# Expert rows: the order of the first batches, eight rows decoded first, a sixteenth buffer, and the place of VectorE's jump

**Trace summary.** One profiled execution on the slowest core, in us unless ns is written; L12 is line 12 of the kernel. 1 busy time (PEld: TensorE's weight loads), 2 busy tenths in 40 slices (PEclk: granted clock), 3 DMA queues, 4 the chain that ended last, 5 costly groups with the idle time before them and its releaser, 6 DMA issues.

```text
span 2648.7 us, 33024 instructions
## 1 busy us (share of the span) xinstructions
PE 2497.1 (94%) x12272; PEld 1967.9 (74%) x12272; DVE 2005.1 (76%) x2976; ACT 1247.6 (47%) x1268; POOL 284.9 (11%) x302
## 2 busy tenths in 40 slices
PE   9999999999999999999999999999999987878787
PEld 8899999898888888888888887888895543333332
DVE  5766655765989898989889895456657877878875
ACT  2554332464778787787877782125522111111011
POOL 0000000000000000000000000000003343333331
PEclk9999999998999999999999999999999999899899
DMA  8454554543999999999999996431759999999997
GB/s 248 143 198 142 182 178 141 158 144 128 345 370 391 370 382 375 375 381 376 380 371 388 369 383 212 151 94 48 232 189 361 421 421 421 421 422 421 421 422 311
DMA packets 339053, 787.23 MB, mean 297 GB/s; under 512 B 24320, under 2 KB 154496, under 8 KB 305920
## 3 DMA queue, kind: packets, MB, share of 16 engines
q1 hardware_dynamic: 298352, 504.46, 54.1%
q0 software_dynamic: 39456, 277.89, 25.7%
q10 hardware_dynamic: 1136, 3.43, 0.3%
HBM read 778.39 MB, written 7.34 MB: 297 GB/s over the span
## 4 chain that ended last, share of the span: by engine, by line
PE 77%; DMA 14%; DVE 4%; issue 3%; ACT 2%; POOL 0%; ACTq 0%; DVEq 0%; POOLq 0%
DMA dense_weights<-in_peer_rows,work 12%; PE banks L829 12%; PE banks L831 12%; PE banks L830 12%; PE banks L627 6%; PE banks L695 5%; PE banks L1270 5%; PE banks L649 4%; PE banks L650 4%; PE banks L653 4%; PE banks L1233 2%; PE banks L559 1%; PE banks L940 1%; DMA squares<-in_peer_rows,work 1%; DVE work L2832 1%
## 5 line engine op out<-in xcount | busy, mean ns | idle before, releaser
L2408 DVE TENSOR_TENSOR weight_tiles_low<-weight_tiles,weight_tiles_high 128x2048 fp32r<-128x2048 f32 x335 | 763.1, 2289 | 91.9 <-ACT weight_tiles_high L1785 89.6
L1785 ACT ACTIVATE weight_tiles_high<-weight_tiles 128x2048 fp32r<-128x2048 f32 x332 | 636.5, 1919 | 182.9 <-DMA weight_tiles<-in_moe_w_down 68.2
L1270 PE MATMUL banks<-dense_weights,work 128*128 128x512 f32 x952 | 462.1, 639 | 108.6 <-DVE work L2832 106.7
L1270 PEld LDWEIGHTS banks<-dense_weights,work 128*128 128x128 f32 x952 | 188.8, 204 | 370.2 <-issue 217.7
L829 PE MATMUL banks<-weight_tiles_high,gathered_parts 128*128 128x512 f32 x896 | 352.6, 393 | 1.1 <-DVE gathered_parts L2419 1.1
L831 PE MATMUL banks<-weight_tiles_high,gathered_parts 128*128 128x512 f32 x896 | 349.3, 390 | 0.0
L830 PE MATMUL banks<-weight_tiles_low,gathered_parts 128*128 128x512 f32 x896 | 348.7, 389 | 0.0
L2822 DVE CUSTOM_DVE_ANT_0 dense_weights<-dense_weights,banks 128x1024 f32<-128x1024 f32 x238 | 285.6, 1219 | 70.3 <-DMA dense_weights<-in_peer_rows,work 69.3
L1530 POOL DMA_INDIRECT dense_weights<-in_peer_rows,work x238 | 224.5, 943 | 700.5 <-DVE work L2799 328.5
L1992 ACT ACTIVATE work<-work,small 128x2 f32<-128x2 f32 x129 | 38.2, 296 | 537.9 <-DVE work L2822 537.6
L2071 DVE TENSOR_TENSOR weight_tiles_low<-weight_tiles,weight_tiles_high 128x2048 fp32r<-128x2048 f32 x85 | 194.1, 2290 | 126.2 <-ACT weight_tiles_high L1551 126.0
(11 more groups left out here) (452 smaller groups left out, 3801.7 us busy)
## 6 DMA issues: line engine op xcount, KB each, us to landing
weight_tiles<-in_moe_w_gate SPq DMA_DIRECT2D x112, 1024.0 KB, 6.5
weight_tiles<-in_moe_w_up SPq DMA_DIRECT2D x112, 1024.0 KB, 6.5
weight_tiles<-in_moe_w_down SPq DMA_DIRECT2D x112, 1024.0 KB, 5.4
weight_tiles<-in_w_in SPq DMA_DIRECT2D x38, 1024.0 KB, 5.9
weight_tiles<-in_w_xkv SPq DMA_DIRECT2D x16, 1024.0 KB, 5.4
weight_tiles<-in_ffn_w_gate SPq DMA_DIRECT2D x11, 1024.0 KB, 5.3
weight_tiles<-in_ffn_w_up SPq DMA_DIRECT2D x11, 1024.0 KB, 5.3
weight_tiles<-in_ffn_w_down SPq DMA_DIRECT2D x11, 1024.0 KB, 4.9
```

Of the source, the lines that this page charges most:

```text
L1270: mm = pe.matmul(halves[half], diag[(first + j) % 8], pair_row(first + j)[:, 1, half * 512:(half + 1) * 512], start=False, stop=end and j ...
L1785: act.activation(high_tile(j), raw_tile(j), ACT.Copy).then_inc(g.high, 1)
L2408: dve.tensor_tensor(low_tile(j), raw_tile(j), high_tile(j).bitcast(F32), ALU.subtract).then_inc(g.split, 1)
```

**Old kernel.**

- median of 3 runs: 2646.86 us (2646.41 to 2647.07)
- the profiled execution: 2650.44 us, its span 2648.7 us
- PE busy: 2497.1 us (94%)
- DVE busy: 2005.1 us (76%)
- ACT busy: 1247.6 us (47%)
- POOL busy: 284.9 us (11%)
- first gather issued: about 1978 us
- GB/s in slices of 66 us, from 1920 us on: 189 361 421 421 421 421 422 421 421 422 311
- share of the chain that ended last: PE 77%, DMA 14%, DVE 4%, issue 3%, ACT 2%

**Computes.**

```python
def peer(h, w_q, sub_keys, expert_u, expert_v):
    """Product-key expert retrieval over N = n_keys^2 single-neuron experts. h: (B,S,D)."""
    B, S, D = h.shape
    nb = (B * S) // PEER_TOKEN_BLOCK
    keys32 = sub_keys.astype(jnp.float32)

    def block_fn(hb):
        tb = hb.shape[0]
        q = jnp.einsum("td,de->te", hb, w_q).astype(jnp.float32).reshape(tb, PEER_HEADS, 2, PEER_HALF)
        scores = jnp.einsum("thpc,hpnc->thpn", q, keys32)
        s_top, i_top = lax.top_k(scores, PEER_TOPK)
        cand = (s_top[:, :, 0, :, None] + s_top[:, :, 1, None, :]).reshape(tb, PEER_HEADS, PEER_TOPK * PEER_TOPK)
        cand_idx = (i_top[:, :, 0, :, None] * PEER_N_KEYS + i_top[:, :, 1, None, :]).reshape(tb, PEER_HEADS, PEER_TOPK * PEER_TOPK)
        best, pos = lax.top_k(cand, PEER_TOPK)
        idx = jnp.take_along_axis(cand_idx, pos, axis=-1).reshape(tb, PEER_HEADS * PEER_TOPK)
        gate = jax.nn.softmax(best, axis=-1).reshape(tb, PEER_HEADS * PEER_TOPK)
        u = jnp.take(expert_u, idx, axis=0)
        act = jax.nn.gelu(jnp.einsum("tkd,td->tk", u, hb).astype(jnp.float32), approximate=False)
        vv = jnp.take(expert_v, idx, axis=0)
        return jnp.einsum("tk,tkd->td", (gate * act).astype(hb.dtype), vv)

    out = lax.map(block_fn, h.reshape(nb, PEER_TOKEN_BLOCK, D))
    return out.reshape(B, S, D)
```

**Patch.** In the stage of the expert rows: VectorE first decodes eight rows of the first unit from the eight best keys of each half (`early_rows`), then all 16 of the unit. The first batch's products and mix come ahead of the second unit's scores on all three engines, and the queries of heads 2 and 3 are spread between the first unit's mixes. From the second unit on a query is made three units ahead in place of four. A row buffer of its own (`spare_row`) is the sixteenth; the buffers on the query weights join the rotation at other rows. The first unit's query is computed with the two halves inside the loop over k. At the end of the first block VectorE's conditional jump now stands before the last additions instead of behind them; both ways contain these additions, and the common one ends with an unconditional jump.

```diff
 X_HIGH_AT, XE_AT = 48, 80
 HE_AT, Y_AT, HID_AT, O_HIGH_AT = 5456, 7680, 0, 4096
 PAIR_ROWS = 2
-ROW_BUFS = 15
+ROW_BUFS = 16
+EARLY = 8
 HEAD_BATCHES = TOPK // PAIR_ROWS
 BLOCK_BATCHES = SLOTS // PAIR_ROWS
 UNITS = 2 * PHEADS
...
 LATE = 4
 BATCH_SLOTS = [(PAIR_ROWS * n, PAIR_ROWS) for n in range(TB * BLOCK_BATCHES - 1)] + [(TB * SLOTS - 2, 1), (TB * SLOTS - 1, 1)]
 N_BATCHES = len(BATCH_SLOTS)
-QUERY_AHEAD = 4
-BUF_JOINS = {11 + i: (i + 1) * TOPK + 4 for i in range(4)}
+QUERY_AHEAD = 3
+BUF_JOINS = {9: 10, 10: 20, 11: 28, 12: 44, 13: 60, 14: 76}
 
 
 def row_buffers():
...
         half_ones = sb("half_ones", [P, P])
         tri = sb("tri", [P, P])
         iota = sb("iota", [P, P])
+        spare_row = sb_under("spare_row", [P, 2 * D])
         gate_bias = sb("gmlp_bias", [P, DEPTH, 3, P])
         spatialT = sb("spatialT", [P, DEPTH, 5, P])
         cols = sb("cols", [P, 474])
...
             i = G.row_at[ROW_BUF[c]]
             if i is None:
                 return squares[:, :, :].rearrange("p k s -> p (k s)").rearrange("p (t d) -> p t d", t=2)
+            if i < 0:
+                return spare_row[:, :].rearrange("p (t d) -> p t d", t=2)
             return dense[:, 2 * D * i:2 * D * (i + 1)].rearrange("p (t d) -> p t d", t=2)
 
         final_ss, final_std, final_rstd = (small[:, 32 + 2 * i:34 + 2 * i] for i in range(3))
...
         x_ready = sem("normed_ready")
         gained_ready, gate_scaled = sem("gained_residual_ready"), sem("a_gate_scaled")
         ffn_gate_scaled = sem("ffn_gate_scaled")
-        rstd_ready, group_rstd_ready = sem("norm_rstd_ready"), sem("group_rstd_ready")
+        group_rstd_ready = sem("group_rstd_ready")
         conv_ready, both_gains_ready = sem("conv_ready"), sem("both_gains_ready")
         c_gate_rest_ready = sem("c_gate_rest_ready")
         mem_gained, mem_rounded = sem("memory_gained"), sem("memory_rounded")
...
                     if b == 0:
                         query_slot = G.plain_tile()
                     bank = G.begin("a", ("first_pq", b))
-                    for i in range(2):
-                        for k in range(KT):
+                    for k in range(KT):
+                        for i in range(2):
                             mm = pe.matmul(bank[:, i * P:(i + 1) * P], weight(query_slot)[:, k, i * P:(i + 1) * P],
-                                           x(k)[:, b * P:(b + 1) * P], start=(k == 0), stop=(k == KT - 1))
+                                           x(k)[:, b * P:(b + 1) * P], start=(k == 0 and i == 0), stop=(k == KT - 1 and i == 1))
                     G.end(mm)
                     if b == 1:
                         G.free()
...
 
                 keys_at = len(G.freed) - 1
                 G.row_at = [RING + HIGH_RING + i for i in range(4)] + [None] + [RING + i for i in range(HIGH_RING)]
-                G.row_at += [(keys_at + 1 + h) % RING for h in range(1, PHEADS)]
+                G.row_at += [(keys_at + 1 + h) % RING for h in range(1, PHEADS)] + [-1]
                 first_query(0)
                 tokens("v", 0)
                 first_scores(0)
...
                 query(1, 0)
                 query(1, 1)
                 halves = [out_banks("v", 0)]
-                scores(1)
-                query(2, 0)
-                query(2, 1)
-                scores(2)
-                query(3, 0)
-                mix(0, halves[0], 0)
-                query(3, 1)
-                scores(3)
                 for n in range(N_BATCHES):
                     u, part = unit_of(n), n % HEAD_BATCHES
                     h = u + QUERY_AHEAD
                     b = 0 if n < BLOCK_BATCHES else 1
-                    if n > 0:
-                        mix(b, halves[b], n)
-                    if h < PHEADS and part in (1, 3):
+                    mix(b, halves[b], n)
+                    if u == 0:
+                        if part == 0:
+                            scores(1)
+                        if part < 2:
+                            query(2, part)
+                        elif part == 2:
+                            scores(2)
+                        elif part in (4, 6):
+                            query(3, part // 2 - 2)
+                        elif part == 7:
+                            scores(3)
+                    elif h < PHEADS and part in (1, 3):
                         query(h, part // 2)
                     elif h < PHEADS and part == 5:
                         scores(h)
...
                         tokens("a", 1)
                     elif u == PHEADS - 1 and part == 1:
                         halves.append(out_banks("a", 1))
-                G.row_freed = [None] * 4 + [(group_done, G.after["norm2_ms"])] + [None] * HIGH_RING + G.freed[keys_at + 2:]
+                G.row_freed = [None] * 4 + [(group_done, G.after["norm2_ms"])] + [None] * HIGH_RING + G.freed[keys_at + 2:] + [None]
 
             mlstm()
             lru()
...
             users = {}
             for c in range(TB * SLOTS):
                 i = ROW_BUF[c]
-                if c % TOPK == 0:
-                    pool.wait_ge(index_ready, c // TOPK + 1)
+                if c == 0 or c == EARLY:
+                    pool.wait_ge(index_ready, c // EARLY + 1)
+                elif c % TOPK == 0:
+                    pool.wait_ge(index_ready, c // TOPK + 2)
                 if i in users:
                     pool.wait_ge(mix_done, batch_of(users[i]) + 1)
                 elif G.row_freed[i]:
...
                 ready("norm2_ms")
                 take(act.activation(row_std, banks_of("norm2_ms")[:, 0:TB], ACT.Sqrt, bias=EPS_AP, scale=1.0 / D))
                 share(0)
-                query(1)
-                scores(1)
-                query(2)
-                scores(2)
-                gelu(0)
-                query(3)
-                scores(3)
                 for n in range(N_BATCHES):
                     u, part = unit_of(n), n % HEAD_BATCHES
-                    if n > 0:
-                        gelu(n)
+                    gelu(n)
                     h = u + QUERY_AHEAD
-                    if part == 2 and u == 0:
-                        share(1)
+                    if n == HEAD_BATCHES:
+                        scores(3)
+                    if u == 0:
+                        if part == 0:
+                            query(1)
+                            scores(1)
+                        elif part == 2:
+                            query(2)
+                        elif part == 3:
+                            scores(2)
+                            share(1)
+                        elif part == 7:
+                            query(3)
+                            share(AHEAD_UNITS)
                     elif part == 5 and h < PHEADS:
                         query(h)
                     elif part == 7 and h < PHEADS:
...
             dve.wait_ge(routing_ready, 1)
             overflow = dve.value_load(extra_flag[0:1, 0:1], min_val=0, max_val=1)
             experts(0)
-            skip_hint = dve.mark_branch_hint_location()
             dve.tensor_tensor(both_gains, cols[:, C3 + FIN_G:C3 + FIN_G + KT], cols[:, C2 + N1_G:C2 + N1_G + KT], ALU.mult).then_inc(both_gains_ready, 1)
-            ready("put")
-            take(dve.tensor_copy(put, bank_of("put")[:, 0:SEQ]))
-            for name in ("y", "scatter_last"):
-                for i in range(KT // 2):
-                    ready((name, i))
-                    if name == "scatter_last":
-                        dve.wait_ge(dve_took, G.took["y", i])
-                    s = hF[:, 2 * i:2 * i + 2, :]
-                    take(dve.tensor_tensor(s, pair(bank_of((name, i))), s, ALU.add))
-            dve.br_lt(overflow, 1, on_true="dve_second_block", on_false="dve_more_tokens").branch_hint(skip_hint)
+
+            def last_rows():
+
+                ready("put")
+                take(dve.tensor_copy(put, bank_of("put")[:, 0:SEQ]))
+                for name in ("y", "scatter_last"):
+                    for i in range(KT // 2):
+                        ready((name, i))
+                        if name == "scatter_last":
+                            dve.wait_ge(dve_took, G.took["y", i])
+                        s = hF[:, 2 * i:2 * i + 2, :]
+                        take(dve.tensor_tensor(s, pair(bank_of((name, i))), s, ALU.add))
+
+            dve.br_lt(overflow, 1, on_true="dve_last_rows", on_false="dve_more_tokens")
             with nc.body("dve_more_tokens", valid_engines=[dve.engine]):
+                last_rows()
                 experts(1)
                 dve.wait_ge(more_took["v"], passes[1].given["v"])
+                dve.br("dve_second_block")
+            with nc.body("dve_last_rows", valid_engines=[dve.engine]):
+                last_rows()
                 dve.br("dve_second_block")
             nc.switch_bb("dve_second_block")
 
...
                                             key_top[:, 1, :].unsqueeze(1).to_broadcast(shape), ALU.add))
                 step.settle()
 
```

(46 more changed lines are left out.)

**After the run.** Change in run time: +0.34%.

The changed kernel took 2656.11 us (median of 7 runs, 2654.73 to 2661.75), the kernel before 2647.57 us beside it (7 runs, 2646.41 to 2651.02): ratio 1.0034, 95% interval 1.0024 to 1.0045. It is slower by about 9 us, where 12 us less had been forecast. In the profiled executions the span is 2653.7 us against 2648.7 us.

A forecast was written before the change was run, and what follows sets the result against it. From about 1978 us the expert rows' gathers at 421 GB/s were taken to bound the kernel, so only idle DMA time could be won there. Gains of 5 + 3 + 4 = 12 us gave 2635 us, range 2627 to 2643.

The forecast's parts named there:

- the jump: End of the first block: VectorE's jump put before the last additions hides its 5.23 us pause in idle time; 5 us gained.
- the earlier start: Before the first gather: eight rows decoded first and the k-outer query start gathers 5 to 6 us earlier, some 3 idle.
- the hole at the start of the gathers: Gathers up to 2040 us: some 8 to 9 us of idle DMA time, less 4.5 us left over; 4 us gained.
- What bounds the stage: Expert rows from about 1978 us: 256 gathers of 1 MB at 421 GB/s bound; only idle DMA time can be won.
- Earlier mixes: First batch's products and mix fall into VectorE's 13.12 us idle before the second unit's keys; mixes some 10 us earlier.
- The joins: Rows where buffers enter the rotation, four rows behind a batch (28, 44, 60, 76): holes of about 1 us each.
- The rival that the prediction named: No gain: unconditional jump costs 5 us on the chain, buffer entries drain the queue 3 us at five places; 2650 us, chance unstated.

**Why the prediction was wrong.**

It forecast 2635 us as a sum of 5 us for the jump, 3 us for the earlier start and 4 us for the hole at the start of the gathers. Measured were 2656.11 us, 9 us more than before. One step failed: what the places cost at which new row buffers enter the rotation. It was put at 4.5 us and came to about 29 us.

- **What bounds the stage: right.** I took it that the DMA engines bound the expert rows at 421 GB/s and that only their idle time can be won or lost. The runs bear it out: with four buffers joining later and nothing else altered, 23.3 us of idle time of the DMA engines went, and the gathers took 21.5 us less. By the Trainium skill, "DMA: Bandwidth & Descriptors", section "Where 436 GB/s comes from", the HBM side binds a transfer between HBM and SBUF at about 358 GB/s, half of what one HBM stack gives two cores, and the fabric's ceiling is 435 GB/s. The trace shows 421 GB/s over hundreds of microseconds with one core at work, so here the measurement decides: it lies above the first figure and near the second. What two cores at work would get no run here shows.
- **The jump: right.** VectorE paused 5.23 us between the last addition of the first block and the first instruction of the second, on the chain of waits, and TensorE with it (busy for 13.45 us of the 20 us from 1620 us on, and for all 20 us in the kernel before with the jump alone moved). With the jump ahead of the additions the next instruction follows at once, and the idle time before the additions is 9.61 us as it was (9.62 us). Moved alone, with its branch hint dropped, it took the kernel from 2644.15 to 2634.98 us, by 4 to 12 us at 95%; 5 us had been forecast. The Trainium skill, "Runtime: NRT & Kernel Launch", section "Instruction fetch mechanics", says that a taken branch out of the window that is already fetched forces a fetch before execution goes on. The trace fits that, and does not show it: the pause was at a jump over the long block for further tokens, and none is seen at the jump to the block directly behind.
- **The earlier start: right.** From VectorE's last addition to the residual ahead of the expert rows (1962.41 us before, 1951.41 us after) to the first gather it took 15.6 us before and 9.6 us after, 6 us less, as forecast. Eight rows were decoded in about 4 us (1956.72 to 1960.76 us), sixteen before in 9.4 us (1968.26 to 1977.68 us). That 3 of the 6 us reach the end was not measured by itself.
- **Earlier mixes: right.** VectorE stood idle for 13.12 us ahead of the second unit's keys; the first batch now falls there, and its mix (TensorE adding the rows, which frees their buffers) starts at 1974.97 us, 13.9 us behind the first gather, where it had started at 2001.24 us, 23.3 us behind. The 5 us in which nothing moved, 2005 to 2010 us, went with it: 424 GB/s from 2000 to 2015 us.
- **The joins: the step that failed.** A buffer that holds query weights joins the rotation at a fixed row, and GpSimd, which issues in order, waits there until TensorE has used the weights. The prediction saw that joins "that come at a batch only four rows behind (rows 28, 44, 60, 76) can leave holes of about 1 us each" and counted 4.5 us for all holes left at the start. Each of the four cost 5 to 7 us, 23.3 us in all, and the joins of rows 10 and 20 another 3 us each. It gave no working for the 1 us. The four rows still to be fetched are 10 us of transfer. Against them stand, by estimate, 15 us from the landing of the batch's second row (row 23 for the join at row 28) to the end of the query, its second half of 3.5 us among them, and some 2 us more until bytes move. Nor is such a hole a single event: it comes back with each of the four units, since 12 rows of transfer and some 16 us of latency make 46 us for 16 rows that need 40 us. The issues of rows 28, 44, 60 and 76 lie 45.9, 46.1 and 45.8 us apart.
- **The main cause of the outcome.** The four buffers that hold the query weights of heads 4 to 7 join the rotation eight rows too early for the order of the work: GpSimd waits 17 to 26 us for each of them, in order, while other buffers are free behind. Shown from both sides: with these four joins eight rows later and nothing else altered, the changed kernel takes 2631.33 us, 12.8 us less than the kernel before on the same chip, where the change as it was made took 8.5 us more than the kernel before beside it; and the kernel before with its joins moved to four rows behind their batch, in place of twelve, takes 2675.2 us, 31 us more than its 2644.15 us. All six joins later give 2627.53 us, 7.5 us less than the kernel before with the jump alone moved (2634.98 us).
- **The rival that the prediction named** had the joins drain the queue by 3 us at five places, 15 us, and the second jump cost 5 us. Its first half came, at twice the price (29 us at six places); its second did not.
- **Left open:** what the sixteenth buffer gives, and what making the queries three in place of four units ahead costs once the joins are late enough. Neither was tried alone. Nor was any join between four and twelve rows behind its batch, nor the jump moved with its hint kept.

**What to carry to other kernels.**

Where one in-order queue issues transfers into a rotation of buffers, a buffer that joins the rotation too early costs more than one that joins later: it holds back all that are free behind it (here some 21 us for four buffers that joined eight rows too early). Place the join by the rows that are still under way when the release comes, and give them the whole way from landing to release and on to the first bytes (here, by estimate, about 17 us, seven rows), not the step that seems to follow it. A hole at such a place in a loop is paid with each turn, so compare the loop's transfer plus latency (here 30 + 16 us) with the transfer time of the rows it serves (here 40 us).

And when work that frees a buffer is moved later (here the queries, from four units ahead to three), the place at which the buffer is first asked for has to move with it.

**What the runs showed of the hardware.**

The same matmuls (f32, 256 columns) ran at two slightly different rates at a granted clock of 1.00. Windows from 265 to 345 us, where TensorE is never idle, of the kernel before:

```profile
265.00:345.00 80.00, 80.00 (x681) 80.00 (x681) 54.87 (x50) 30.23 (x21) 0.00 (x0) 1.00 0.57 185
```

and of the kernel before with the jump alone moved, whose source is the same up to here:

```profile
265.00:345.00 80.00, 80.00 (x708) 80.00 (x707) 58.24 (x55) 32.24 (x22) 0.00 (x0) 1.00 0.60 192
```

There are 681 matmuls in one and 708 in the other, 281 and 276 ns each. Of six profiled executions three had the slower rate here (the kernel before, the same with joins at early rows, and the changed kernel), three the faster one, and by 422 us ScalarE is 6.3 us ahead in the kernel with the jump alone moved. The rate is not even fixed for one execution. These are 20 us each of the changed kernel:

```profile
300.00:320.00 20.00, 20.00 (x172) 20.00 (x172) 13.10 (x13) 8.36 (x6) 0.00 (x0) 1.00 0.59 181
...
360.00:380.00 20.00, 20.00 (x179) 20.00 (x178) 8.35 (x4) 5.99 (x4) 0.00 (x0) 1.00 0.51 179
```

It goes from 172 to 179 matmuls within the execution, while the kernel before, at the same work, stays at 172 from 360 to 380 us. Whether the rate comes with the kernel or with the single execution was not tested, and the cause stays open. It is a reason to read a change in one stage from that stage's own start and end, and to trust a difference of a few microseconds in the total only with its interval.
